# Half of the expert rows gathered before the last block's store, and the down weights rounded ahead of the store's wait

## The diff under test

GpSimd waits for all stores but that of the last used block, then gathers each token's row with the smaller number (four indirect DMAs, into buffers of their own); after the last store it gathers the other four. VectorE orders row numbers and weights in a new function. ScalarE rounds block j's down weights before it waits for block j-1's results and issues their store, instead of after. The next layer's first weights wait for the early gathers instead of for the seventh gather of the old order. One more block of `y_rows` is set to zero at the start.

```diff
-def if_used(cnt, engine, used, j, compute=True):
+def if_used(cnt, engine, used, j, compute=True, otherwise=None):
...
     with engine.Else():
+        if otherwise:
+            otherwise()
...
+        rows_o = sb("rows_o", [P, 2, NT], I32)
+        w_ord = sb("w_ord", [P, 2, NT])
...
+        early = [qT[:].rearrange("p h c -> p (h c)")[:, D_MODEL:2 * D_MODEL], qn[:].rearrange("p t h d -> p (t h d)")[:, 0:D_MODEL]]
+        early += [work[:, i:i + 2, :].rearrange("p a c -> p (a c)") for i in (0, 2)]
...
                         if j + 1 < BLOCKS:
                             high_until(q_of["up_e", l, j + 1])
+                        if j < BLOCKS:
+                            high_until(q_of["down_e", l, j])
                         if j >= 1:
                             y = y_blk[(j - 1) % 2]
                             act.wait_ge(*af("pj2_free", ("y0", l, j - 1)))
...
+            def order(l):
+
+                row = [few[:, 5 + i, :] for i in range(2)]
+                low, high, first_low, first_high, a, b = (few[:, i, :] for i in (0, 1, 2, 3, 4, 7))
+                nc.vector.tensor_tensor(low, row[0], row[1], ALU.min)
+                nc.vector.tensor_tensor(high, row[0], row[1], ALU.max)
+                nc.vector.tensor_tensor(first_low, row[0], row[1], ALU.is_lt)
+                step(nc.vector.tensor_tensor(first_high, row[0], row[1], ALU.is_ge), ("order", l, 0))
+                nc.vector.tensor_copy(rows_o[:, 0, :], low)
+                nc.vector.tensor_copy(rows_o[:, 1, :], high).then_inc(*ev("rows_ordered", l))
+                for i, m in enumerate(((first_low, first_high), (first_high, first_low))):
+                    nc.vector.tensor_tensor(a, w_tok[:, 0, :], m[0], ALU.mult)
+                    step(nc.vector.tensor_tensor(b, w_tok[:, 1, :], m[1], ALU.mult), ("order", l, 1 + 2 * i))
+                    step(nc.vector.tensor_tensor(w_ord[:, i, :], a, b, ALU.add), ("order", l, 2 + 2 * i))
...
+                order(l)
                 dve.wait_ge(*af("experts_known", l))
...
                 for t in range(NT):
                     xs = x[:, t, :]
                     dve.wait_ge(*af(f"gathered0_{t}", l))
-                    step(nc.vector.scalar_tensor_tensor(out=xs, in0=gate[:, t, :], scalar=w_tok[:, 0, t:t + 1], in1=xs,
-                                                        op0=ALU.mult, op1=ALU.add), ("mix", l, t))
+                    nc.vector.scalar_tensor_tensor(out=xs, in0=early[t], scalar=w_ord[:, 0, t:t + 1], in1=xs,
+                                                   op0=ALU.mult, op1=ALU.add).then_inc(*ev("mixed", (l, t)))
+                for t in range(NT):
+                    xs = x[:, t, :]
+                    dve.wait_ge(*af("mixed", (l, t)))
                     dve.wait_ge(*af(f"gathered1_{t}", l))
...
+                def all_but_last(end):
+
+                    j = end - 2
+                    pool.wait_ge(*af(f"y_stored{j % 2}", (l, j)))
+                    pool.wait_ge(*af(f"y_stored{(j - 1) % 2}", (l, j - 1)))
...
                 from_block(N_EXP)
+                pool.wait_ge(*af("rows_ordered", l))
+                for t in range(NT):
+                    pool.indirect_dma_start(early[t], None, y_rows,
+                                            bass.IndirectOffsetOnAxis(ap=rows_o[:, 0, t:t + 1], axis=0)).then_inc(
+                        *ev(f"gathered0_{t}", l, 16))
                 for i in range(2):
                     j = BLOCKS - 1 - i
                     pool.wait_ge(*af(f"y_stored{j % 2}", (l, j)))
 
                 for t in range(NT):
-                    for i in range(2):
-                        pool.indirect_dma_start((gate, merged)[i][:, t, :], None, y_rows,
-                                                bass.IndirectOffsetOnAxis(ap=rows_i[:, i, t:t + 1], axis=0)).then_inc(
-                            *ev(f"gathered{i}_{t}", l, 16))
+                    pool.indirect_dma_start(gate[:, t, :], None, y_rows,
+                                            bass.IndirectOffsetOnAxis(ap=rows_o[:, 1, t:t + 1], axis=0)).then_inc(
+                        *ev(f"gathered1_{t}", l, 16))
...
-                    sp.wait_ge(*af("gathered1_2", l - 1))
+                    sp.wait_ge(*af("gathered0_3", l - 1))
```

More of the change, by code:

```diff
@@ L244, in trunk @@
         merged = sb("merged", [P, NT, D_MODEL])
-        logit = [sb(f"logit{i}", [P, 512]) for i in range(3)]
-        probT = sb("probT", [P, 512])
+        work = sb("work", [P, 4, 512])
+        logit = [work[:, i, :] for i in range(3)]
+        probT = work[:, 3, :]
         aux = sb("aux", [P, HEADS, 512])
@@ L1722, in ffn @@
                     dve.wait_ge(*af(f"gathered0_{t}", l))
-                    step(nc.vector.scalar_tensor_tensor(out=xs, in0=gate[:, t, :], scalar=w_tok[:, 0, t:t + 1], in1=xs,
-                                                        op0=ALU.mult, op1=ALU.add), ("mix", l, t))
+                    nc.vector.scalar_tensor_tensor(out=xs, in0=early[t], scalar=w_ord[:, 0, t:t + 1], in1=xs,
[3 more added lines that the diff above has]
+                    dve.wait_ge(*af("mixed", (l, t)))
                     dve.wait_ge(*af(f"gathered1_{t}", l))
-                    nc.vector.scalar_tensor_tensor(out=xs, in0=merged[:, t, :], scalar=w_tok[:, 1, t:t + 1], in1=xs,
+                    nc.vector.scalar_tensor_tensor(out=xs, in0=gate[:, t, :], scalar=w_ord[:, 1, t:t + 1], in1=xs,
                                                    op0=ALU.mult, op1=ALU.add).then_inc(*ev("x_ready", (l + 1, 0, t)))
@@ L1860, in _ @@
                 low_until(q_of["up_e", l, N_EXP - 1], used)
+                def all_but_last(end):
+                    j = end - 2
+                    pool.wait_ge(*af(f"y_stored{j % 2}", (l, j)))
+                    pool.wait_ge(*af(f"y_stored{(j - 1) % 2}", (l, j - 1)))
                 def from_block(j):
                     pool.wait_ge(*af("w_high", q_of["up_e", l, j]))
-                    with if_used(cnt, pool, used, j):
+                    with if_used(cnt, pool, used, j, otherwise=lambda: all_but_last(j)):
                         low_until(q_of["up_e", l, j])
@@ L1868, in from_block @@
                             from_block(j + 1)
+                        else:
+                            all_but_last(BLOCKS)
                 from_block(N_EXP)
+                pool.wait_ge(*af("rows_ordered", l))
[3 more added lines that the diff above has]
+                        *ev(f"gathered0_{t}", l, 16))
                 for i in range(2):
@@ L1890, in _ @@
             to_zero = [x_rows[j * P:(j + 1) * P, :] for j in range(BLOCKS)]
-            to_zero += [y_rows[j * P:(j + 1) * P, :] for j in range(N_EXP, BLOCKS)]
+            to_zero += [y_rows[j * P:(j + 1) * P, :] for j in range(N_EXP - 1, BLOCKS)]
             def zero_rows(j):
```

## What the kernel has to compute

```python
def moe_ffn(h, ...):
    ...
    _, local = lax.top_k(in_group, TOP_K)            # TOP_K = 2
    idx = grp[..., None] * EXPERTS_PER_GROUP + local
    w = jnp.take_along_axis(scores, idx, axis=-1)
    w = w / jnp.sum(w, axis=-1, keepdims=True)
    ...
    out = swiglu(h, sh_gate, sh_up, sh_down)
    for e in range(N_EXPERTS):
        out = out + combine[..., e:e + 1] * swiglu(h, w_gate[e], w_up[e], w_down[e])
    return out
```

## The kernel as it stood

| what | value |
|---|---|
| median of 3 runs | 1868.9 us (1868.11 to 1870.92) |
| profiled execution | 1870.2 us, its span 1868.4 us |
| PE busy | 1635.3 us, 88% |
| DVE busy | 1094.8 us, 59% |
| ACT busy | 732.1 us, 39% |
| POOL busy | 788.3 us, 42% |
| stretch 850 to 900 us (expert blocks of layer 0) | PE 48.70 us busy, DMA 380 GB/s, granted clock 1.00 |
| stretch 1840 to 1868 us (end of layer 1) | PE 0.76 us busy, DVE 10.88, POOL 9.63, DMA share 0.68 |

### One profiled run, no edit

One profiled execution on the slowest core, in us unless ns is written; L12 is line 12 of the kernel. 1 busy time (PEld: TensorE's weight loads), 2 busy tenths in 40 slices (PEclk: granted clock), 3 DMA queues, 4 the chain that ended last, 5 costly groups with the idle time before them and its releaser, 6 DMA issues.

```text
span 1868.4 us, 22999 instructions
## 1 busy us (share of the span) xinstructions
PE 1635.3 (88%) x8880; PEld 1363.8 (73%) x8880; DVE 1094.8 (59%) x1825; ACT 732.1 (39%) x1003; POOL 788.3 (42%) x291
## 2 busy tenths in 40 slices
PE   5899987799999988999649999878999988999992
PEld 5787775568777768888538877656877776888881
DVE  5426557665756655777551444775465565487774
ACT  1333234423332242676433233443342323356760
POOL 2334434154465544345234434224445443535442
PEclk9999988799999999999869999889999999999996
DMA  8245245226554228799452232222323222779994
GB/s 282 68 136 177 85 141 153 82 78 193 166 172 154 66 74 290 279 383 381 178 180 91 79 117 79 90 71 68 124 99 95 90 90 90 264 274 381 384 363 159
DMA packets 248921, 314.22 MB, mean 168 GB/s; under 512 B 8160, under 2 KB 196192, under 8 KB 248800
## 3 DMA queue, kind: packets, MB, share of 16 engines
q1 hardware_dynamic: 231568, 255.38, 41.5%
q10 hardware_dynamic: 12080, 38.34, 5.3%
q0 software_dynamic: 5152, 18.88, 2.8%
HBM read 268.54 MB, written 44.04 MB: 167 GB/s over the span
## 4 chain that ended last, share of the span: by engine, by line
PE 54%; DVE 21%; POOL 9%; ACT 5%; DMA 5%; issue 4%; ACTq 1%; SPq 1%; DVEq 0%; POOLq 0%
PE pj L441 13%; PE pj L442 13%; PE pj L443 13%; POOL w_lo L1806 6%; PE ov L595 4%; PE sc L579 4%; ACT w_hi L896 2%; DVE hT_lo L1642 2%; DVE ada_part L1268 2%; PE pj L569 2%; DMA raw<-in_w_in 2%; PE tr L587 2%; POOL merged L1834 2%; DVE aux L1451 2%; ACT hT_hi L896 2%
## 5 line engine op out<-in xcount | busy, mean ns | idle before, releaser
L441 PE MATMUL pj<-w_hi,hT_hi 128*128 128x256 f32 (+3 forms) x1744 | 619.9, 355 | 21.1 <-POOL w_lo L1806 14.3
L1806 POOL TENSOR_TENSOR w_lo<-raw,w_hi 128x2048 fp32r<-128x2048 f32 (+2 forms) x85 | 390.4, 4594 | 560.2 <-ACT w_hi L896 560.1
L442 PE MATMUL pj<-w_lo,hT_hi 128*128 128x256 f32 (+3 forms) x1744 | 597.8, 343 | 0.0
L443 PE MATMUL pj<-w_hi,hT_lo 128*128 128x256 f32 (+3 forms) x1744 | 597.2, 342 | 0.0
L441 PEld LDWEIGHTS pj<-w_hi,hT_hi 128*128 128x128 f32 x1744 | 338.3, 194 | 79.4 <-POOL w_lo L1806 20.9
L443 PEld LDWEIGHTS pj<-w_hi,hT_lo 128*128 128x128 f32 x1744 | 336.3, 193 | 37.2
L442 PEld LDWEIGHTS pj<-w_lo,hT_hi 128*128 128x128 f32 x1744 | 337.8, 194 | 32.2 <-issue 0.5
L896 ACT ACTIVATE w_hi<-raw 128x2048 fp32r<-128x2048 f32 (+2 forms) x94 | 178.3, 1897 | 198.9 <-PE pj L443 139.2
L1800 POOL TENSOR_TENSOR raw<-raw,cond 128x1024 f32<-128x1024 f32 x80 | 152.6, 1914 | 160.7 <-DMA raw<-in_w_ada 160.7
L1268 DVE TENSOR_REDUCE ada_part<-raw 128x128 f32<-128x1024 f32 x80 | 157.8, 1973 | 1.7 <-POOL raw L1800 1.6
L1030 ACT ACTIVATE logit<-logit,mneg 128x128 f32<-128x128 f32 (+1 forms) x96 | 54.0, 563 | 215.0 <-DVE mneg L1444 215.0
(11 more groups left out here) (302 smaller groups left out, 2539.8 us busy)
## 6 DMA issues: line engine op xcount, KB each, us to landing
raw<-in_w_in SPq DMA_DIRECT2D x48, 1024.0 KB, 6.3
raw<-in_w_ada SPq DMA_DIRECT2D x80, 512.0 KB, 3.9
y_rows<-val ACTq DMA_DIRECT2D x34, 512.0 KB, 6.8
x_rows<-mask SPq DMA_DIRECT2D x23, 512.0 KB, 8.1
raw<-in_e_up SPq DMA_DIRECT2D x11, 1024.0 KB, 13.8
gate<-in_e_up SPq DMA_DIRECT2D x11, 1024.0 KB, 13.6
gate<-in_e_gate SPq DMA_DIRECT2D x10, 1024.0 KB, 12.9
merged<-in_e_down SPq DMA_DIRECT2D x10, 1024.0 KB, 11.5
```

The lines of the kernel that those rows point to most:

```text
L441: nc.tensor.matmul(dst, sta[0], mov[0], start=first, stop=False)
L442: nc.tensor.matmul(dst, sta[0], mov[1], start=False, stop=False)
L443: return nc.tensor.matmul(dst, sta[1], mov[0], start=False, stop=final)
L1806: nc.gpsimd.tensor_tensor(wlo(p), raws(p), whi(p).bitcast(F32), ALU.subtract).then_inc(*ev("w_low_by_pool", p))
```

## Timing with the edit

The kernel needs nearly the same time, 0.43% less.

The changed kernel takes 1861.4 us (median of 6 runs, 1859.08 to 1863.5), the kernel before 1869.09 us over its 6 runs (1865.0 to 1870.92): a ratio of 0.9957, 95% interval 0.9946 to 0.9968, 7.7 us less. The profiled execution took 1861.79 us, its span is 1860.0 us.

A forecast was written before the change was run, and what follows sets the result against it. The prediction took a serial tail after each layer's last expert block (store landing, eight gathers, additions) as the bound. Net savings of 8.1 us in layer 1 and 5.3 in layer 0 made 13.4 of 1868.9: 1855.5 us, range 1850 to 1862.

The forecast's parts named there:

- Four steps of a chain off each tail: Behind each layer's last store: four of eight gathers move ahead of it, saving 8.2 us in layer 1, 7.6 in layer 0.
- The early gathers' traffic on the last store: Each layer's end: early gathers share the DMA engines with the last store, giving back an estimated 1.5 us a layer.
- The next layer's weights on the late gathers: Layer 0's tail: the next layer's weights load during the late gathers, giving back an estimated 1.5 us.
- Early rounding: Last block's chain: ScalarE starts rounding down weights earlier, saving 1.9 us in layer 1 and an estimated 1.2 in layer 0.
- No change in the blocks between: Blocks before the last: PE 97% busy, chain through the up weights, DMA at 380 GB/s; no effect expected.
- The rival of a slower block loop: All 34 blocks: rounding before the store delays ScalarE, the 10.35 us loop grows 0.6 us, time 1876; slower given 0.04.
- Sorting: Before block 0: about eleven small DVE operations order row numbers, mostly inside a 1.33 us idle, costing 0.5 us a layer.

## Afterwards

### Why the prediction was right in direction and range, and wrong in size

**The time.** Forecast were 1855.5 us, 1850 to 1862, and 13.4 us less than before. Measured were 1861.4 and 7.7 us less, at the upper edge of the range. The main cause of the gain is that four of eight gathers left the serial stretch behind the last store. With the gathers put back behind the store, and nothing else changed, the kernel took 1865.2 us instead of 1858.3 (both with the next layer's weights loaded late), and the two tails 77.1 instead of 72.6 us. (A layer's tail runs from the last scaling of the block before the last to the next layer's first features, or to the end of the kernel.) The changed kernel loads the weights early and gives 3.3 us of this back (75.9 us). So of the 7.7 us measured about half, 3.8 us, is what the gathers' place still brings; the kernel with all gathers late, 1865.2 us, has the other half, by the early rounding and by adding each tile's two rows in separate passes. The tails lost 6.6 us in place of 13.4. Of the missing 6.8 us, 2.8 are the last stores landing later than was allowed for and 1.7 the weights beside the late gathers, both collisions on the DMA engines.

**Four steps of a chain off each tail (8.2 and 7.6 us): held in kind.** From the first gather behind the store to the start of the last addition, layer 1 fell from 18.67 to 11.08 us, 7.6 us. In layer 0 it fell from 17.59 to 14.87, and to 11.63, 6.0 us, once the weights kept out of it. Part of that came by another way than forecast. With all eight gathers behind the store but the additions regrouped, layer 1's stretch was already 15.2 us. There the output stores started only when all gathers had been issued; in the order of the kernel before they ran among the gathers. No run changed the grouping alone. At the end of the changed kernel the four output stores run closer together, and from the last addition to the end it is 5.32 us instead of 4.31, which the sum did not have.

**The early gathers' traffic on the last store, estimated at 1.5 us a layer: mis-sized, the step that failed most.** From the last store's issue to the first gather behind it took 7.53 us in layer 0 and 7.32 in layer 1, against 5.34 and 3.67 before: 2.2 and 3.65 us. Without the early gathers in layer 1 (the output then lacks half of the expert rows) it was 3.67 again, and the store landed 2.9 us after its issue instead of 6.6. The estimate of 1.5 us came from no row of the trace. The early gathers can't start until the store of the block before has landed. In layer 1 that store was issued at 1825.10 and landed at 1828.0, and the first gather started at 1830.45, 5.8 us before the last store's issue. The four took 4.6 to 6.9 us to land, the last at 1841.1, so three of them were still under way when the store was issued at 1836.28. The Trainium skill (DMA: Bandwidth & Descriptors, Latency and other measured facts) gives HBM access as 0.2 us on average and 2 us at high load, with a smaller fixed cost of a DMA under lighter HBM load. The direction agrees with the store's 2.9 and 6.6 us here, but the 3.7 us between them is more than that figure, and these runs do not separate latency from shared bandwidth.

**The next layer's weights on the late gathers, estimated at 1.5 us: half of what it cost.** The changed kernel loads them once the early gathers have landed. With their wait moved back behind the third late gather, layer 0's tail was 3.0 us shorter (37.18 against 40.17) and the time 1858.3 us. In the changed kernel both move 2.1 MB at the same time, and a gather landed in 8.5 us instead of 5.4. The weights were ready 8 us before ScalarE read them, so loading early had nothing to gain.

**Early rounding, 3.1 us on the last blocks: right in the stretch, wrong as a term of the sum.** From the last scaling of the block before to the issue of the last store, the changed kernel saved 1.95 us in layer 0 and 1.19 in layer 1. Only 1.07 and 0.85 us of that is an earlier start of TensorE's last twelve matmuls. The rest is luck with the clock: they took 4.58 and 5.14 us at a mean granted clock of 0.63 and 0.55, where it had been 5.46 and 5.48 us at 0.50. Alone the rounding shortened the tails by 3.1 us, and the time to 1866.4 us, not clear of noise. With the early gathers in place it is worth nothing that shows: without it the kernel took 1861.3 us against 1861.4. Layer 0 shows why. The start of the early gathers hangs on the store of the block before, which the rounding does not move (0.77 us after that block's last scaling with it, 0.78 without). So a last store that is issued 1.95 us earlier meets more of their traffic: it landed in 6.8 us with the rounding and 5.2 without, and the first gather behind it came only 0.36 us earlier. Two terms were added that compete for one resource. In layer 1 the late rounding was made good by a higher clock (matmuls of 4.33 us at 0.67), the store was issued as soon (12.07 us after the scaling against 12.03), and yet it landed 1.0 us sooner; why stays open.

**No change in the blocks between: held.** In layer 0, GpSimd's operations on the up weights of two blocks in a row start 10.37 us apart before (800.55 and 810.92) and 10.34 after (800.42 and 810.76). Over nearly the whole block loop, from VectorE's first operation on weights (756.54 before, 756.42 after) to the last scaling of the block before the last (914.89 and 914.75), it is 158.35 us before and 158.33 after. The rival of a slower block loop did not happen. The store of each block is not held up by the rounding put ahead of it.

**Sorting, 0.5 us a layer: smaller.** Its operations, twelve and not eleven, ran from 752.73 to 754.18 us, in VectorE's idle. The next one there, hT_lo, started at 755.12, where it had started at 754.25, but GpSimd's next operation on weights (759.07 against 759.18) came 0.1 us earlier than before.

**Sum.** The terms are: up to the last store's issue; from there to the first gather behind it; from there to the last addition; the rest. Layer 0: 1.95 - 2.19 + 2.72 + 0.01 = 2.5 us instead of 5.3. Layer 1: 1.19 - 3.65 + 7.59 - 1.01 = 4.1 us instead of 8.1.

### What to carry to other kernels

Moving transfers ahead of a serial point doesn't take them out of the time: ask when they can start, how long they run, and which transfer on the critical path is issued in the meantime. Here 2 MB of gathers were taken out of the chain behind a store and more than doubled that store's landing. When a wait that keeps a prefetch away from critical transfers is loosened, look first whether the prefetched data are wanted sooner. Savings on a chain add up only while nothing else decides the chain's next step. Where a step waits for a signal that both an engine and a DMA give, hold the DMA's landing beside the name that the timeline gives: here it named ScalarE's queue where the store's landing came last.

### What the runs showed of the hardware

- A DMA issued from ScalarE's queue didn't wait for the activation ahead of it: the rounding runs from 1824.30 for 1.91 us and the store is issued at 1825.10, in its midst. The price of "a rounding ahead of each store" that the rival counted on isn't there.
- A store of 512 KB from SBUF to HBM landed 2.9 us after its issue on idle DMA engines, and 6.6 us with three gathers of 512 KB in flight. In layer 0 of the changed kernel it took 6.8 us, issued 5.1 us after the first early gather, and with the rounding undone 5.2 us, issued 7.1 us after it.
- The last block's matmuls run at a changing clock. In layer 1 TensorE stood idle for 5 to 6 us before them. Over the twelve of them the mean granted clock was 0.50 before (1.2 GHz throughout, 5.48 us), 0.55 in the changed kernel (5.14 us) and 0.67 with the rounding undone (4.33 us). With the rounding undone the first six start 0.43 us apart (clock 0.50) and the last five 0.22 to 0.24 us apart (clock 1.00), so the clock rose from 1.2 to 2.4 GHz on the way. A stretch of one block can differ by 1 us by the clock alone.
- ScalarE's way through the six unused blocks, from the last store's issue to its last signal, took 4.5 us in layer 0 with quiet DMA engines (before, rounding alone, all gathers late), and 6.2 us with early gathers in flight and the weights late, where it ended after the store's landing (5.5 us) and held the gather up. That it is slower when the DMA engines are busy is what these few traces show; why was not tried.
